# A decoder trunk on eight cores: the exponential's table, the order on VectorE and unequal column tiles in layer 1

### Which function is being tuned?

```python
def block(x, c, pos, kv_cache, conv_prev, ...):
    mod = jax.nn.silu(c) @ w_ada + b_ada
    sh1, sc1, gt1, sh2, sc2, gt2 = [m[:, None, :] for m in jnp.split(mod, 6, axis=-1)]
    h = rms_norm(x, g1) * (1 + sc1) + sh1
    z = h @ w_in                       # q 1024 | k 256 | v 256 | gu 1024 | gv 1024
    q, k, v, gu, gv = jnp.split(z, [...], axis=-1)
    q = rope(...); k = rope(...)
    attn = swa_prompt(q, k, v, sinks)  # 128 previous keys + self, softmax with a sink per head
    u = jax.nn.gelu(gu)
    gvn = rms_norm(jax.nn.gelu(gv), gm_gain)
    gm = chunk_spatial_gate(u, gvn, gm_ws, gm_bs)
    x = x + gt1 * (jnp.concatenate([attn, gm], axis=-1) @ w_out)
    h2 = rms_norm(x, g2) * (1 + sc2) + sh2
    f, conv_state = conv_ffn(h2, conv_prev, w_gate, w_up, conv_w, conv_b, w_down)
    return x + gt2 * f, ...
# d_model 2048, prompt 4 x 2048, 32 samples of one position, d_ff 5632, window 128; a last rms_norm follows
```

### Which lines change?

In layer 1 the cuts of the columns move, so that the tiles are 390, 390 and 250 columns (388, 390, 250 in the MLP), and the buffers of the normalisation are laid out for 390. In each attention step that has an exponential, ScalarE first makes an exponential of one column into a spare tile, ahead of the copy of qT. VectorE's order in a step was: maxima, rope of q, both normalisations, rope of k, copy of P transposed, sum of squares of this step's gv. It becomes: maxima, first normalisation, sum of squares of the previous step's gv, second normalisation, rope of q, rope of k, copy of P transposed.

```diff
-         dict(kb=2, qb=3, o0=382, n0=382, f0=384, cut=[382, 727, 1070, 1412], fcut=[384, 727, 1070, 1412])]
+         dict(kb=2, qb=3, o0=382, n0=382, f0=384, cut=[382, 772, 1162, 1412], fcut=[384, 772, 1162, 1412])]
...
-    tn = [place("tn%d" % i, NO + 6272 + 6208 * i, [128, 4, 388]) for i in range(2)]
+    tn = [place("tn%d" % i, NO + 6272 + 6240 * i, [128, 4, 390]) for i in range(2)]
...
+        spare = mem("spare", [128, 1])
...
+        def act_exp_table():
+
+            act.activation(out=spare[:, :], in_=eps[:, 0:1], func=AF.Exp)
+
...
             for t in range(steps):
+                if inside(t - 3):
+                    act_exp_table()
                 if inside(t - 2):
                     act_qT(*pn(t - 2))
...
-        def dve_pnorm(p, n):
-            for i in (1,) if qs[n] == "small" else range(2):
...
+        def dve_pnorm(p, n, i):
...
                 if inside(t - 3):
                     dve_max(*pn(t - 3))
+                    if qs[pn(t - 3)[1]] != "small":
+                        dve_pnorm(*pn(t - 3), 0)
+                if gv_at(t - 1):
+                    dve_gv(*gv_at(t - 1))
+                if inside(t - 3):
+                    dve_pnorm(*pn(t - 3), 1)
                 if inside(t - 1):
                     dve_q(*pn(t - 1))
-                if inside(t - 3):
-                    dve_pnorm(*pn(t - 3))
...
-                if gv_at(t):
-                    dve_gv(*gv_at(t))
+            if gv_at(steps - 1):
+                dve_gv(*gv_at(steps - 1))
```

More of the change, by code:

```diff
@@ L338, in dve_gain @@
                                      [128, 16, 5]), op0=ALU.add, op1=ALU.mult).then_inc(*up("gain5", (l, pi)))
-    NO = REGION - 24960
+    NO = REGION - 25024
     sq = [place("sq%d" % i, NO + 3136 * i, [128, 4, 392], BF16) for i in range(2)]
-    tn = [place("tn%d" % i, NO + 6272 + 6208 * i, [128, 4, 388]) for i in range(2)]
-    rs = [place("rs%d" % i, NO + 18688 + 1568 * i, [128, 392]) for i in range(4)]
+    tn = [place("tn%d" % i, NO + 6272 + 6240 * i, [128, 4, 390]) for i in range(2)]
+    rs = [place("rs%d" % i, NO + 18752 + 1568 * i, [128, 392]) for i in range(4)]
     x0 = place("x0", 0, [128, NCH, 128])
@@ L1238, in dve_max @@
                     *up("sink", key))
-        def dve_pnorm(p, n):
-            for i in (1,) if qs[n] == "small" else range(2):
[L1242 to L1256, removed]
+        def dve_pnorm(p, n, i):
+            small = qs[n] == "small"
+            s = st[2] if small else st[i]
+            key = (l, p, n, i)
+            R, w = (64, 1) if small else (128, 4)
+            dve.wait_ge(*at("exp", key))
+            dve.wait_ge(*at("e_sink", key))
+            dve.tensor_tensor(out=s[0:R, 5, 0:w], in0=s[0:R, 3, 0:w], in1=s[0:R, 4, 0:w], op=ALU.add).then_inc(
+                *up("den", key))
+            dve.wait_ge(*at("den", key))
+            dve.reciprocal(out=s[0:R, 6, 0:w], in_=s[0:R, 5, 0:w]).then_inc(*up("rden", key))
+            dve.wait_ge(*at("rden", key))
+            for hh in range(w):
+                part = Ps[:, :] if small else P[i][:, hh, :]
+                ins = dve.tensor_scalar(out=part, in0=part, scalar1=s[0:R, 6, hh:hh + 1], scalar2=None, op0=ALU.mult)
+            ins.then_inc(*up("p_norm", key))
         def dve_pT(p, n):
```

### What does the profiler show before the change?

How to read it: one execution, slowest core, us unless ns; L and a number is a source line. 1 busy time by engine, 2 the same in 40 slices (tenths; PEclk the granted TensorE clock), 3 DMA queues, 4 the chain that set the end, 5 groups by cost and what they waited for, 6 DMA issues and landing times.

```text
span 3198.9 us, 59704 instructions; the slowest of 8 cores (3191.1 to 3198.9 us)
## 1 busy us (share of the span) xinstructions
PE 2960.4 (93%) x22076; PEld 1845.7 (58%) x22076; DVE 1773.9 (55%) x4436; ACT 906.8 (28%) x1921; POOL 148.8 (5%) x285
## 2 busy tenths in 40 slices
PE   2299889999999999999999798999999999999996
PEld 1155446656666666666665444566666666666664
DVE  0657753474555555555545687546555555555546
ACT  3247751151111111111113477504211111111124
POOL 0000000000000000000000000000000000000000
PEclk8599989999999999999999999999999999999998
DMA  9965469666866676667675911474784433344424
GB/s 227 167 110 82 84 108 228 115 106 114 141 108 104 113 117 114 106 105 133 106 120 90 162 29 18 91 175 75 128 145 80 80 71 69 74 80 80 80 55 106
DMA packets 59931, 343.46 MB, mean 107 GB/s; under 512 B 5592, under 2 KB 20216, under 8 KB 23808
## 3 DMA queue, kind: packets, MB, share of 16 engines
q0 software_dynamic: 40208, 286.64, 52.2%
q1 hardware_dynamic: 19440, 52.99, 6.4%
HBM read 607.30 MB, written 21.01 MB: 196 GB/s over the span
## 4 chain that ended last, share of the span: by engine, by line
PE 83%; DMA 9%; DVE 3%; ACT 3%; issue 2%; DVEq 0%; ACTq 0%; POOL 0%; POOLq 0%; SPq 0%
PE P L1676 21%; PE P L1688 20%; PE P L1639 17%; PE P L1387 7%; DMA ring<-w_all 6%; PE P L678 3%; PE P L941 3%; PE P L1660 3%; PE P L808 3%; PE P L776 2%; PE P L318 2%; DMA x_keep<-xT 1%; ACT Pr L1015 1%; PE P L382 1%; DVE P L1232 1%
## 5 line engine op out<-in xcount | busy, mean ns | idle before, releaser
L1355 DVE SCALAR_TENSOR_TENSOR xT<-P,modT,xT 128x386 f32<-128x386 f32 (+5 forms) x1152 | 682.3, 595 | 545.1 <-PE P L1639 377.2
L1676 PE MATMUL P<-hT,ring 128*128 128x388 bf16 (+2 forms) x3120 | 514.2, 320 | 0.0
L1688 PE MATMUL P<-hT,ring 128*128 128x386 bf16 (+2 forms) x3120 | 509.4, 318 | 0.0
L1734 ACT ACTIVATE c<-P,table_s 128x386 f32<-128x386 f32 (+3 forms) x264 | 172.2, 654 | 1172.6 <-PE P L1676 1172.6
L1688 PEld LDWEIGHTS P<-hT,ring 128*128 128x128 bf16 x3120 | 304.2, 97 | 177.8
L1676 PEld LDWEIGHTS P<-hT,ring 128*128 128x128 bf16 x3120 | 303.7, 98 | 177.1 <-issue 1.2
L1639 PE MATMUL P<-gT,ring 128*128 128x386 bf16 (+2 forms) x2208 | 389.3, 319 | 0.0
L1783 DVE TENSOR_TENSOR gT<-c,P 128x386 bf16<-128x386 f32 (+2 forms) x264 | 140.9, 534 | 371.3 <-PE P L1688 337.5
L1639 PEld LDWEIGHTS P<-gT,ring 128*128 128x128 bf16 x2208 | 214.8, 97 | 129.6
L1639 PE MATMUL P<-gT,far 128*128 128x343 bf16 (+2 forms) x1248 | 216.0, 315 | 0.0
L292 POOL DMA_DIRECT2D ring<-w_all x202 | 106.6, 529 | 2311.3 <-PE P L1688 1215.4
(11 more groups left out here) (194 smaller groups left out, 3157.3 us busy)
## 6 DMA issues: line engine op xcount, KB each, us to landing
ring<-w_all POOLq DMA_DIRECT2D x202, 1024.0 KB, 12.6
far<-w_all POOLq DMA_DIRECT2D x60, 1024.0 KB, 12.7
away<-w_all POOLq DMA_DIRECT2D x10, 1024.0 KB, 14.0
xT<-x SPq DMA_DIRECT2D x4, 2320.0 KB, 46.3
xT<-x SPq DMA_DIRECT2D x2, 4060.0 KB, 25.1
y<-xT SPq DMA_DIRECT2D x8, 686.0 KB, 5.9
xT<-x_keep SPq DMA_DIRECT2D x1, 3605.0 KB, 18.2
xT<-x_keep SPq DMA_DIRECT2D x1, 3090.0 KB, 40.7
```

What stands on the lines that cost most here:

```text
L1355: ins = dve.scalar_tensor_tensor(out=xT[:, m, xc(a):xc(a) + p], in0=bank[b][:, 0:p], scalar=modT[:, l, gate + m, 0:1], in1=xT[:, m, xc(a): ...
L1676: ins = pe.matmul(bank[b][:, 0:z - a + 2], v[:, k, :], hT[:, k, hc(a) - 2:hc(z)], start=(k == 0), stop=(k == NCH - 1))
L1688: ins = pe.matmul(bank[b][:, 0:z - a], v[:, 16 + k, :], hT[:, k, hc(a):hc(z)], start=(k == 0), stop=(k == NCH - 1))
L1734: act.activation(out=ring_c(fc, ti)[:, 0:p], in_=bank[b][:, 0:p], func=AF.Identity, bias=tab("cb", l * 44 + fc, l * 44 + fc + 1), scale=ta ...
```

### How long did it take before?

| | before |
|---|---|
| time, median of 3 (lowest, highest) | 3203.7 us (3199.4, 3206.7) |
| profiled execution: its time, its span on the slowest core | 3200.0 us, 3198.9 us |
| spans of the eight cores | 3191.1 to 3198.9 us |
| TensorE busy (matmuls) | 2960.4 us, 93% |
| VectorE, ScalarE busy | 1773.9 us (55%), 906.8 us (28%) |
| chain that ended last: TensorE, DMA, VectorE, ScalarE | 83%, 9%, 3%, 3% |

### What did the forecast say?

TensorE, busy 93% of the span, was taken to bound the kernel. From 3203.7 us, 14 us less waiting in attention and 3 us more at the projection gave about 3193 us, range 3183 to 3205.

### Faster or slower?

The edit hardly moved the run time (-0.33%).

The changed kernel takes 3190.6 us (median of 6 runs) where the kernel before took 3201.1 us in the same series: ratio 0.9967, 95% interval 0.9955 to 0.998. That is 10.5 us less. The comparison leaves out executions in which some cores ran at a lower clock; one run of the changed kernel, at 3454.9 us, is such a one.

The account below looks back on a forecast made before the run.

Parts of the forecast that it names:

- The step that failed: Attention steps, before each P: table load 1.28 us, rope of q 2.1, sum of squares 0.68 form one chain; change removes all three.
- Attention, forecast at 14 us less: Attention steps: of TensorE's 19.0 us in 26 waits for the normalised P, the change takes 14 us off.
- the waits for P would nearly vanish: Attention steps: P ready 1 to 1.5 us earlier, more than TensorE's mean wait of 0.73 us.
- the steps with a k/v block: Attention steps with a k/v block: TensorE is mostly on time already, so little time comes back.
- The tiles, forecast at +3 us: End of layer 1's projection: last squares come about 3 us later, so TensorE's 4.7 us wait grows by 3 us.
- the forecast's own figures: Last tile's sixteen groups: VectorE has 20.9 us for about 21.4 of work at 342 columns, some 15.5 for 20.3 at 250.
- the later squares and the smaller final operations cancel: Kernel's end: squares about 3 us later, given back by stores and final operations falling from 3.96 us to about 2.9.
- the matmuls of 390, 390 and 250 columns cost what those of three tiles near 343 cost: Layer 1's matmuls: same TensorE cost, columns over 2.4 GHz plus about 3 ns each, if 250 columns hide the weight load.

### Why the prediction came out as it did

The forecast was 3193 us, ranging from 3183 to 3205; measured were 3190.6 us against 3201.1 before, 10.5 us less where 10.7 were forecast. The sum is good, but one of its arguments is wrong and two terms were missing.

**The main cause** of the measured gain is that the exponential's table load and the rope of q were moved together. With the attention changes alone and the old tiles the kernel took 3194.4 us against 3205.8, and the two attention stages were 11.0 us shorter. With the table load moved alone it took 3204.7 us (ratio 1.0000), with VectorE's order changed alone 3206.8 us (ratio 1.0004). Neither half gives anything; together they give it all.

The two stand side by side between a step's maxima and its normalised P: ScalarE had the table load (1.28 us) and then the exponentials, VectorE the rope of q (2.1 us) and then the normalisations, one for each of two head groups. One step of the kernel before, core 1:

```profile
1971.34 0.21 ACT L1019 ACTIVATE st<-st 128x4 f32<-128x4 f32 x1
...
1972.36 0.69 DVE L1141 TENSOR_TENSOR qb<-ta,tb 128x512 bf16<-128x512 f32 x1
...
1972.97 0.15 DVE L1248 TENSOR_TENSOR st<-st 128x4 f32<-128x4 f32 x1
...
1973.23 0.24 ACT L1019 ACTIVATE st<-st 128x4 f32<-128x4 f32 x1
...
1974.30 0.16 DVE L1248 TENSOR_TENSOR st<-st 128x4 f32<-128x4 f32 x1
```

The first group's exponentials were complete at 1971.55 us, but VectorE roped until 1973.05 and opened the first normalisation only then; the second group's were complete at 1973.47, before VectorE came to them at 1974.30. So the rope set P, and the table load lay hidden beside it.

**The step that failed** is that the table load, the rope and the sum of squares stand in one chain before P, so that taking each off shortens it. They do not. With only the load moved, VectorE was still roping when the exponentials were done, and the waits for P did not fall (20.9 us against 16.7 before, medians over the eight cores). With only VectorE's order changed, the rope gone from before P and the sum of squares moved, the waits for P fell to 10.2 us, but now the exponentials behind the load came last: VectorE idled for them, 6.0 us in a stretch of 70 us where it had not idled before. The rope started only after that, and TensorE waited for its roped q, 5.4 us (7.1 on the slowest core), a wait that the kernel before did not have. The rope had filled a gap that the table load made. With both moved the waits for P are 4.1 us and the wait for q 0.7. And the sum of squares was no link worth naming: left where it was, with the other two moved, the attention stages took 439.1 us against 438.3. The rope moved alone, without load and sum of squares, was not tried.

**Attention, forecast at 14 us less**, measured 11.0 us with the old tiles and 12.8 us in the changed kernel, one execution each. The forecast that the waits for P would nearly vanish held (19.0 us became 3.7 on the slowest cores). That less came back than was removed was put down to the steps with a k/v block; they did keep their 12.6 us (layer 1, core 1), but the other steps are limited too. From one transposition of q to the next they mostly take 10.8 us now, where they took 10.5 to 12.1 (layer 1, core 1), because ScalarE's copies behind the GELU end last. This is such a step's end, the attention changes alone, core 1:

```profile
1964.00 1.28 ACT L1100 ACT_TABLE_LOAD   x1 [1.68 <-PE P L942]
...
1965.29 0.60 ACT L1100 ACTIVATE Gall<-P 128x512 bf16<-128x512 f32 x1
...
1965.78 0.59 ACT L1064 ACTIVATE actA<-P 128x512 bf16<-128x512 f32 x1
...
1966.26 1.03 ACT L1049 ACTIVATE PT<-P 128x1024 bf16<-128x1024 bf16 x1
1966.52 0.39 PE L865 MATMUL P<-KT,qT 64*128 64x256 bf16 x4 [0.72 <-ACT actA L1064]
...
1967.44 0.38 PE L832 MATMUL P<-tableb_s,qb 128*128 128x128 bf16 x4 [0.52 <-ACT PT L1049]
```

The gv matmuls release the GELU's table load; GELU, the copy of the output and the copy of P transposed follow on ScalarE, and TensorE waits 0.72 us for a PSUM bank that the second frees and 0.52 us for the third. The waits for P have become waits for ScalarE; that nothing but these holds the step at 10.8 us was read from the trace and not tried.

**The first missing term** is TensorE's clock. Over both attention stages TensorE's idle time fell only from 51.2 to 45.7 us; the rest of the gain is that its matmuls, the same ones, took 390.7 us in place of 397.1 (medians over the cores; with the attention changes alone 45.0 and 392.4). The granted clock stood at 0.5, the 1.2 GHz level, for 29.0 us of the two stages before, for 15.4 us in the changed kernel and 20.5 us with the attention changes alone, but for 30.7 us with either half alone. In the kernel before on core 1 it was 0.50 from 1953.8 to 1957.2 us, behind two waits for P:

```profile
1951.75 0.61 PE L889 MATMUL P<-tableb_s,Pr 128*128 128x128 bf16 x8 [1.28 <-DVE Pr L1255]
1953.08 0.61 PE L889 MATMUL P<-tableb_s,Pr 128*128 128x128 bf16 x8 [0.73 <-DVE Pr L1255]
...
1954.88 4.76 PE L808 MATMUL P<-ring,hT 128*128 128x512 bf16 x16
...
1966.83 3.62 PE L808 MATMUL P<-ring,hT 128*128 128x512 bf16 x16
```

The sixteen matmuls at 1954.88 took 4.76 us, those of the next step 3.62. So about half of the attention's gain is clock, and a forecast that counts waits alone has no term for it. That the clock fell less often because TensorE waited less is read from these traces and was not tried by itself.

**The tiles, forecast at +3 us**, measured +2.9 us at the projection's end, by the mechanism that was forecast: behind 250 columns TensorE finishes sooner than VectorE can finish the tile before, and the last squares come later. The size does not follow from the forecast's own figures, 21.4 us of work in 20.9 us at 342 columns and 20.3 in 15.5 at 250, which would give 4.3 us more. At the kernel's end the forecast was that the later squares and the smaller final operations cancel. The last squares start 6.2 us after TensorE's last projection matmul (core 1 of the changed kernel) in place of 3.4 us (core 7 of before), and the last eight final products take 3.20 us where they took 3.96 and about 2.9 were forecast:

```profile
3163.60 1.04 ACT L372 ACTIVATE sq<-xT 128x1000 bf16<-128x1000 f32 x1
3164.75 0.55 PEld L382 LDWEIGHTS P<-sq,tableb_s 128*128 128x128 bf16 x4 [5.41 <-issue]
3164.78 0.99 PE L382 MATMUL P<-sq,tableb_s 128*128 128x250 bf16 x4 [5.16 <-ACT sq L372]
...
3171.90 3.20 DVE L1853 SCALAR_TENSOR_TENSOR xT<-xT,table_s,rs 128x250 f32<-128x250 f32 x8
```

The final products were done 17.7 us after TensorE's last projection matmul, and 16.7 us before: within 1 us of cancelling. Stores and cores scatter by several us behind that.

**The second missing term** is -2.5 us in layer 1's MLP loop. The forecast held that the matmuls of 390, 390 and 250 columns cost what those of three tiles near 343 cost. The wide split indeed costs nothing, and 250 columns still hide the weight load; but of the old tiles, 345, 343 and 342 columns, two were odd, and one of them began at an odd column. With even tiles of nearly the old width (346, 342, 342) and everything else as before, the loop took 868.0 us against 870.9. So the tiles net to about +0.4 us instead of +3 (2.9 less 2.5), and measured alone they gave a ratio of 0.9988 (0.9969 to 1.0007), no difference that can be measured. Attention gave 1 to 3 us less than forecast and the tiles 2.6 us more; that these two misses cancel, so that the sum came out within 0.2 us of the forecast difference, is luck.

### What carries over to other kernels?

Before taking a delay off a chain, look for the engine that works beside it over the same stretch. A delay that ends ahead of the other engine's is worth nothing alone, and taking off the later one only uncovers it; an experiment with one of them alone would have thrown this change away. An operation moved out of the way may have been filling a gap: check what the engine does in its place, and who needs its result next. Where TensorE waits, compare its granted clock too: part of what a wait costs can stand in the matmuls behind it. A gain at one wait goes only as far as the next engine allows; and a last tile that is made small to shorten the tail needs the engine behind TensorE to keep up with it, so count that engine's work for the tile before over the last tile's matmuls.

### What did the runs show of the hardware?

A matmul with an odd number of columns costs more than its columns, and more again when they begin at an odd column. Over one pass of the MLP loop of layer 1 (144 matmuls, 96 of them odd before) the period was 21.04 us with widths 345, 343, 342 and their like and 20.97 us with even ones of the same sum, whether 344, 342, 342 or 388, 390, 250; that is 0.07 us over 96 matmuls, about 0.7 ns each, and 2.5 to 3 us over layer 1. The matmuls' own starts on core 1 of the kernel before split this, at a granted clock of 1.00 (medians, within groups of sixteen beside the gates): 342 columns from an even column take 145.0 ns, 343 from an even column 145.9, 343 from an odd column 146.6, which is 2.5, 3.0 and 3.7 ns over their columns at 2.4 GHz. The gates' 345 columns take 146.7 and 147.5 ns, 2.9 and 3.7 ns over theirs. An even width from an odd column occurs in no run, and what in TensorE makes the difference was not looked into.

With even widths a group of 48 matmuls and 1034 x 16 columns takes 7.02 us, 2.6 ns more for each matmul than its columns at 2.4 GHz. The Trainium skill, "TensorE: Matmul & The Clock Gate", section "Wait — 56ns, not 53.3ns?", has N / 2.4 GHz plus about 2.5 ns for back-to-back matmuls. The even tiles agree with it; the group with two odd widths of three, at 7.04 us, comes to 3.1 ns.

A core's tail, from TensorE's last projection matmul to the end of its span, took between 28.0 and 35.3 us on the eight cores of one execution of the kernel before, with the same work on each. A change of one or two us at the end of this kernel can't be read from the span of one core.
